# Hybrid decoder layer on 8 cores: the S5 branch of each 512-token tile computed inside the FFN of the tile before, in chunks of 8 tokens instead of ahead of all tiles in chunks of 16

## What was changed

The prologue keeps only the half ahead, the block of keys and values, and the sample tokens (18 blocks). The first state is a weighted sum over 32 chunks of 16, in four parts, instead of a scan. The core's own tokens are handled per tile: the S5 work of tile 0 stands in the attention of tile 0, that of tile t+1 in `F` and `Dn` of tile t. It uses chunks of 8 tokens (64 a tile), and the transposed activations that the tile has anyway. The tables (`wb`, `tt`, `wd`) go to DRAM in the prologue and come through the weight ring, like `w_u`, the qkv weights and `w_glu`; the ring has 62 parts a tile instead of 50, 61 of them full. The sigmoid of the gate becomes a tanh of half the argument. Rows are read in their natural order. Prologue casts are 24 parts instead of 20.

```diff
@@ ring
-    wst = din("wst", [50, 128, 2048]); ...
+    wst = din("wst", [56, 128, 2048]); ...
+        for i in range(3):
+            wtake("qk", 0, i)
+        wtake("wu", 0, 0); wtake("wu", 0, 1); wtake("wb", 0, 0); wtake("wb", 0, 1)
+        for hh in range(2):
+            wtake("tt", 0, hh); wtake("wd", 0, hh)
+        wtake("glu", 0)
@@ prologue, order of TensorE and ScalarE
-        order += [("usT", 0), ("uTo", 4), ("uTo", 5), ("uTo", 6), ("uTo", 7)]
-        order += [("V", 1, 0), ("K", 3), ("V", 1, 1), ("V", 1, 2), ("V", 1, 3)]
-        order += [("Y", 0), ("Y", 1), ("Vs", 0), ("Y", 2), ("Y", 3), ("Ys", 0)]
-        order += [("Z", 0), ("Z", 1), ("G", 0), ("Z", 2), ("G", 1), ("Z", 3), ("G", 2), ("Zs", 0), ("G", 3), ("Gs", 0)]
+        order += [("usT", 0), ("V", 0), ("V", 1), ("B", 3), ("V", 2), ("kv0T", 0), ("K", 0), ("K", 1), ("V", 3), ("K", 2), ("Vs", 0), ("K", 3)]
+        order += [("Ys", 0), ("Zs", 0), ("Gs", 0)]
@@ prologue, VectorE: weighted sums instead of scans
+            def part_sum(q):
...
+                for m in range(4):
+                    sc(e.tensor_tensor(out=va[:, m], in0=VR[:, m], in1=wr[:, m], op=ALU.mult), "rot")
...
+                sc(e.tensor_reduce(out=SR[:, 16 * q:16 * q + 16], in_=bR.rearrange("p m s c -> p (m s) c"), op=ALU.add, axis=mybir.AxisListType.X), "rot")
@@ prologue, GpSimd: tables of C for 9 powers instead of 17
-                c_r = crel[:, 4 * q:4 * q + 4, :].unsqueeze(2).broadcast_to([128, 4, 17, 16])
+                c_r = crel[:, 4 * q:4 * q + 4, :].unsqueeze(2).broadcast_to([128, 4, 9, 16])
@@ main part, TensorE
+            def s5_u(t, i):
+                key = ("U2", t, i)
+                ps = ps_open(e, key)
+                w = [w_ready(e, ("wu", t, m)).rearrange("p (k c) -> p k c", c=256) for m in range(2)]
+                e.wait_ge(S["xT1"], xT_no[t, 3] + 1)
+                at = actT[:, :, 0:512].rearrange("p k (c s) -> p k s c", s=8)
+                for o in range(2):
+                    for kc in range(8):
+                        for m in range(2):
+                            ins = e.matmul(ps[64 * m:64 * m + 64, 256 * o:256 * o + 256], lhsT=at[:, kc, 1 + 2 * i - o], rhs=w[m][:, kc, :], start=(kc == 0), stop=(kc == 7), tile_position=(0, 64 * m))
+                ins.then_inc(ps_sem(key), 1)
+            def s5_v(t, q):      # 16 matmuls of 64 outputs, 64 columns
...
+            def s5_y(t, hh):
...
+                for i in range(4):
+                    for m in range(2):
+                        for g2 in range(2):
+                            e.matmul(ps[g2][64 * m:64 * m + 64, 128 * i:128 * i + 128], lhsT=uT2[:, 8 * hh + 2 * i + g2, 64 * m:64 * m + 64], rhs=wt[:, m, 2 * i + g2, :],
+                                     start=(i == 0), stop=False, tile_position=(0, 64 * m))
+                    for ri in range(2):
+                        for m in range(2):
+                            for g2 in range(2):
+                                ins = e.matmul(ps[g2][64 * m:64 * m + 64, 128 * i:128 * i + 128], lhsT=Hp2[64 * g2:64 * g2 + 64, ri, 8 * m + 4 * hh + i, 0:64], rhs=wd[64 * g2:64 * g2 + 64, m, i, ri, :],
+                                               start=False, stop=(i == 3 and ri == 1), tile_position=(64 * g2, 64 * m))
...
+            def s5_glu(t):
...
+                    for kc in range(4):
+                        ins = e.matmul(ps, lhsT=w[:, kc, ct * 128:(ct + 1) * 128], rhs=zTb2[:, kc, :, :].rearrange("p c s -> p (c s)"), start=(kc == 0), stop=(kc == 3))
@@ def F, TensorE, between the steps ft of the FFN
+                    if ti < 3:
+                        if ft in (2, 3):
+                            s5_u(ti + 1, 2 * ft - 4)
+                            s5_u(ti + 1, 2 * ft - 3)
+                        elif ft == 4:
+                            s5_uT(ti + 1, 0)
+                            s5_uT(ti + 1, 1)
+                        elif ft in (7, 17):
+                            for q in (0, 1) if ft == 7 else (2, 3):
+                                s5_v(ti + 1, q)
@@ down projection, TensorE
+                            if (hf, fgp) == (0, 1):
+                                s5_y(ti + 1, 0)
+                                s5_y(ti + 1, 1)
+                            elif (hf, fgp) == (1, 0):
+                                s5_zT(ti + 1, 0)
+                                s5_zT(ti + 1, 1)
+                            elif (hf, fgp) == (1, 1):
+                                s5_glu(ti + 1)
@@ main part ahead of tile 0, TensorE
             q_turn((0, 4))
+            for i in range(4):
+                s5_u(0, i)
             scores_half(0, 0)
             scores_half(0, 1)
+            s5_uT(0, 0)
+            s5_uT(0, 1)
             for j in range(4):
...
+                if j in (0, 2):
+                    s5_v(0, j)
+                    s5_v(0, j + 1)
                 p_turn(j)
                 weighted(j)
...
+            s5_y(0, 0)
+            s5_y(0, 1)
+            s5_zT(0, 0)
+            s5_zT(0, 1)
+            s5_glu(0)
             for ti in range(4):
                 M(ti)
@@ casts after the prologue: into the attention of tile 0
-            for n in range(20, 24):
+            for n in range(24, 32):
                 cast(e, n)
```

More of the change, by code:

```diff
@@ L162, in build, with whome, wtake @@
         wfree = {}
-        def wtake(key):
+        home = {}
+        def whome(*name):
+            home[name] = len(home)
+        for i in range(3):
+            whome("qk", i)
+        whome("wu", 0); whome("wu", 1); whome("glu")
+        for dg in range(4):
+            whome("g1", dg); whome("g2", dg); whome("b", dg)
+        for hf in range(2):
+            whome("o", hf, 0); whome("o", hf, 1)
+        for fg in range(11):
+            whome("fg", fg); whome("fu", fg)
+        for hf in range(2):
+            for g in range(6):
+                whome("fd", hf, g)
+        NCAST = len(home)
+        assert NCAST == 56
+        whome("wb", 0); whome("wb", 1); whome("tt", 0); whome("wd", 0); whome("tt", 1); whome("wd", 1)
+        def wtake(*key):
             n = len(wslot)
@@ L167, in wtake, with whome_of @@
             wparts[key] = 16 * (n // 8 + 1)
+        def whome_of(key):
+            return home[(key[0],) + key[2:]]
+        for i in range(3):
+            wtake("qk", 0, i)
[3 more added lines that the diff above has]
+        wtake("glu", 0)
         for ti in range(4):
+            more = ti < 3
             for dg in range(4):
-                wtake(("g1", ti, dg)); wtake(("g2", ti, dg)); wtake(("b", ti, dg))
+                wtake("g1", ti, dg); wtake("g2", ti, dg); wtake("b", ti, dg)
             for hf in range(2):
-                wtake(("o", ti, hf, 0)); wtake(("o", ti, hf, 1))
+                wtake("o", ti, hf, 0); wtake("o", ti, hf, 1)
+            if more:
+                for i in range(3):
+                    wtake("qk", ti + 1, i)
             for fg in range(11):
-                wtake(("fg", ti, fg)); wtake(("fu", ti, fg))
+                if more and fg == 1:
+                    wtake("wu", ti + 1, 0); wtake("wu", ti + 1, 1)
+                if more and fg == 3:
+                    wtake("wb", ti + 1, 0)
+                if more and fg == 8:
+                    wtake("wb", ti + 1, 1)
+                wtake("fg", ti, fg); wtake("fu", ti, fg)
             for hf in range(2):
                 for g in range(6):
-                    wtake(("fd", ti, hf, g))
+                    if more and (hf, g) == (0, 4):
+                        for hh in range(2):
+                            wtake("tt", ti + 1, hh); wtake("wd", ti + 1, hh)
+                    if more and (hf, g) == (1, 4):
+                        wtake("glu", ti + 1)
+                    wtake("fd", ti, hf, g)
         wkeys = list(wslot)
@@ new lines, in build @@
+        UTR = carve([128, 16, 64]); UTI = carve([128, 16, 64])
+        Rtab = carve([128, 16, 64])
+        CARR = carve([128, 16]); CARI = carve([128, 16]); R8 = carve([128, 16])
+        kR = carve([128, 16]); kI = carve([128, 16])
+        AHEAD = apos["o"]
+        mkn = carve([128, 256], BF16); mk0 = carve([128, 256], BF16)
+        smask = carve([128, 16]); sk8 = carve([128, 8]); sk8s = carve([128, 1])
+        xs_f = [carve([128, D]) for _ in range(4)]
+        apos["o"] = 0
+        WB = carve([128, 2, 16, 2, 128], BF16)
@@ L350, in build @@
             elif step[0] == "Vs":
[L351 to L354, removed]
+                bank.take("Vs", 7)
             elif step[0] == "Ys":
@@ L357, in build @@
                 bank.take(("ys", 1), 5)
[L358 to L363, removed]
             elif step[0] == "Zs":
-                bank.take("zs", 0)
+                bank.take("zs", 6)
             elif step[0] == "Gs":
-                bank.take("gs", 4)
+                bank.take("gs", 7)
         def x_src(x):
@@ new lines, in ssm_sp @@
+            kdv = kd.rearrange("(b m) (g h) f -> b h (m g) f", b=2, h=16)
+            for hh in range(2):
```

(143 more changed lines are left out.)

866 lines of the change are left out of this document (428 added, 438 removed).

## The computation

```python
# per layer, x (4, 4096, 1024) for the prompt, (128, 1, 1024) for the sample
h = rms_norm(x, norm1_g)
proj = h @ w_in                       # q 512 | k 128 | v 128 | u 512 | merge gates 2 x 1024
attn_out = sliding-window attention (128 keys, 8 heads, 2 kv heads, rotary, sinks)
# S5 branch: 32 groups of 16 channels, one 64-dim complex diagonal state per group
h_t = lambda_bar * h_{t-1} + B_bar u_t          # scan over positions
y_t = Re(C h_t) + d * u_t
z = gelu(y);  ssm_out = z * sigmoid(z @ w_glu + b_glu)
merged = sigmoid(g1) * (attn_out @ w_branch_attn) + sigmoid(g2) * (ssm_out @ w_branch_ssm)
x = x + merged @ w_out
x = x + (silu(h2 @ w_ffn_gate) * (h2 @ w_ffn_up)) @ w_ffn_down     # h2 = rms_norm(x); D_FF 2816
y = rms_norm(x, norm_f_g)             # also k/v of the last 128 tokens and the last S5 states
```

## The kernel as it stood

| | |
|---|---|
| time, median of 3 (range) | 1255.88 us (1252.79 to 1258.31) |
| profiled execution: its span, slowest core | 1257.1 us (cores 1240.4 to 1257.1) |
| TensorE busy, matmuls | 1027.6 us (82%) |
| VectorE, ScalarE, GpSimd busy | 668.0, 522.8, 235.1 us |
| DMA | 186.67 MB, mean 148 GB/s |
| mean granted TensorE clock of the eight cores | 0.911 to 0.925 |

### Profiler output for the unedited kernel

One profiled execution on the slowest core, in us unless ns is written; L12 is line 12 of the kernel. 1 busy time (PEld: TensorE's weight loads), 2 busy tenths in 40 slices (PEclk: granted clock), 3 DMA queues, 4 the chain that ended last, 5 costly groups with the idle time before them and its releaser, 6 DMA issues.

```text
span 1257.1 us, 21375 instructions; the slowest of 8 cores (1240.4 to 1257.1 us)
## 1 busy us (share of the span) xinstructions
PE 1027.6 (82%) x6399; PEld 565.6 (45%) x6486; DVE 668.0 (53%) x1308; ACT 522.8 (42%) x1099; POOL 235.1 (19%) x199
## 2 busy tenths in 40 slices
PE   2877665193758759999999999999999989789995
PEld 1445433162323325444445444444544458368842
DVE  4894278984334335564555565456555454334433
ACT  4877653085454226441445453063644133222202
POOL 0577385001033010311010121010021101000000
PEclk9898896596757879999999999999999999889998
DMA  8567814998937997994695346484343348134322
GB/s 242 146 130 147 151 36 74 107 179 181 152 68 174 161 178 199 177 183 171 187 272 145 105 134 173 157 244 144 123 131 121 122 164 254 51 118 152 128 92 69
DMA packets 56590, 186.67 MB, mean 148 GB/s; under 512 B 12160, under 2 KB 18464, under 8 KB 55296
## 3 DMA queue, kind: packets, MB, share of 16 engines
q1 hardware_dynamic: 43008, 128.88, 34.8%
q0 software_dynamic: 13472, 56.42, 25.5%
HBM read 204.85 MB, written 37.03 MB: 192 GB/s over the span
## 4 chain that ended last, share of the span: by engine, by line
PE 51%; DVE 8%; ACT 6%; issue 5%; DMA 3%; POOL 2%; DVEq 0%; ACTq 0%; POOLq 0%; SPq 0%
PE ps L2156 15%; PE ps L2117 11%; PE ps L2188 10%; PE ps L2134 4%; PE vv L2000 4%; DMA arena<-wcast 3%; DVE arena L1579 3%; ACT arena L1860 2%; PE ps L2172 2%; POOL arena L1445 2%; DVE arena L1590 1%; ACT arena L1949 1%; PE ps L1990 1%; PE ps L2095 1%; PE vv L2085 1%
## 5 line engine op out<-in xcount | busy, mean ns | idle before, releaser
L2156 PE MATMUL ps<-arena 128*128 128x512 bf16 (+1 forms) x1730 | 313.0, 340 | 2.3 <-ACT arena L1910 0.7
L2156 PEld LDWEIGHTS ps<-arena 128*128 128x128 bf16 x1760 | 170.7, 98 | 132.1 <-issue 4.6
L2117 PE MATMUL ps<-arena 128*128 128x512 bf16 (+1 forms) x792 | 149.6, 345 | 14.7 <-DMA arena<-wcast 6.9
L2188 PE MATMUL ps<-arena 128*128 128x512 bf16 (+1 forms) x626 | 138.1, 379 | 0.6
L1935 ACT ACTIVATE arena<-ps 128x512 f32<-128x512 f32 (+1 forms) x110 | 56.6, 514 | 168.8 <-PE ps L2156 156.8
L1445 POOL TENSOR_TENSOR arena<-arena 128x1024 bf16<-128x1024 f32 x32 | 60.4, 1891 | 308.3 <-DVE arena L1592 308.3
L2117 PEld LDWEIGHTS ps<-arena 128*128 128x128 bf16 x800 | 79.1, 100 | 79.9 <-issue 20.7
L1722 DVE SCALAR_TENSOR_TENSOR arena<-ps,arena 128x512 f32<-128x512 f32 (+1 forms) x92 | 63.6, 691 | 92.7 <-PE ps L2188 73.5
L1694 DVE SCALAR_TENSOR_TENSOR arena<-arena,ps 128x512 f32<-128x512 f32 (+1 forms) x110 | 64.3, 585 | 84.9 <-ACT arena L1935 82.8
L1698 DVE TENSOR_TENSOR arena<-ps,arena 128x512 bf16<-128x512 f32 (+1 forms) x110 | 64.7, 588 | 63.0 <-PE ps L2156 55.0
L2188 PEld LDWEIGHTS ps<-arena 128*128 128x128 bf16 (+1 forms) x638 | 61.7, 97 | 76.3 <-issue 2.1
(11 more groups left out here) (247 smaller groups left out, 1498.1 us busy)
## 6 DMA issues: line engine op xcount, KB each, us to landing
arena<-wcast SPq DMA_DIRECT2D x192, 512.0 KB, 4.7
wcast<-wst POOLq DMA_DIRECT2D x48, 512.0 KB, 14.9
arena<-xo POOLq DMA_DIRECT2D x32, 512.0 KB, 10.8
y<-arena POOLq DMA_DIRECT2D x16, 512.0 KB, 4.6
arena<-xp SPq DMA_DIRECT2D x14, 512.0 KB, 4.8
arena<-xo SPq DMA_DIRECT2D x13, 512.0 KB, 8.2
arena<-w_u SPq DMA_DIRECT2D x1, 2048.0 KB, 13.9
arena<-kd SPq DMA_DIRECT2D x8, 256.0 KB, 12.7
```

Source lines behind the costliest of these rows:

```text
L2117: ins = e.matmul(ps[:, 0:n], lhsT=w[:, kc, dc], rhs=x[:, kc, c0:c0 + n], start=(kc == 0), stop=(kc == nk - 1))
L2156: ins = e.matmul(ps[:, 0:n], lhsT=w[:, kc, ff * 128:(ff + 1) * 128], rhs=h2T[:, kc, lc:lc + n], start=(kc == 0), stop=(kc == 7))
L2188: ins = e.matmul(ps[0:rows, :], lhsT=hT[:, fgp * 8 + kc, j * 128:j * 128 + rows], rhs=wd[kc // 4][:, kc % 4, :], start=(kc == 0), stop=(kc ...
```

## Measured

New time over old: 1.1123, so slower.

| | before | after |
|---|---|---|
| time, median (range) | 1256.77 us (1252.79 to 1258.31, 4 runs) | 1397.76 us (1396.88 to 1444.68, 4 runs) |
| ratio, 95% interval | | 1.1123 (1.1094 to 1.1152): slower by 141 us |
| span of the profiled execution, slowest core | 1257.1 us | 1395.6 us |
| TensorE, VectorE busy | 1027.6, 668.0 us | 1045.9, 707.0 us |
| DMA | 186.67 MB, 148 GB/s | 206.07 MB, 148 GB/s |

The 1444.68 us is a run in which one die ran slower; the ratio leaves it out. The page after, span in 40 slices (34.9 us each), to be set beside the same four lines of before. In these views PE is TensorE, PEld its weight loads, DVE VectorE, ACT ScalarE, POOL GpSimd, SPq the DMA queue of SyncE; L2285 is line 2285 of the kernel, x16 counts instructions, and `...` marks lines left out.

A forecast was written before the change was run, and what follows sets the result against it. It took TensorE as nearly always working from tile 0's branch matmuls and mostly idle before. 1256 us less 119 (prologue), plus 40 (tile 0) and 81 (tiles 1 to 3), less 10 (cast waits), gave 1248 us, range 1208 to 1290.

The forecast's parts named there:

- forecast 79 sooner: Ahead of tile 0's branch matmuls: prologue gain of 119 us against 40 us paid by tile 0 for its S5 work.
- forecast 71 more: In the tiles: 81 us of S5 work added to tiles 1 to 3, less 10 us of tile 0's cast-weight wait.
- the new TensorE work is 26 us a tile: Per tile: input, state and output matmuls, transposes and gate sum to 26 us; narrow matmuls 44 ns each, since two overlap.
- 11 was forecast: Per tile: the 128 input matmuls of 256 columns take 11 us, at twice the columns of the before's narrow matmuls.
- a stall of 1 us makes it 27 us a tile: Full FFNs of tiles 1 to 3: 26 us of work plus 1 us stall each, 81 us in all.
- the prologue ends at 188, a gain of 119: Prologue: sixteen of 34 blocks removed, so it ends at 188 us, 119 us sooner than the 307.5 us before.
- The 73 us behind the last projections: Prologue's end: chunk sums, remaining GpSimd tables, Toeplitz store and sample outputs take 73 us after 18 blocks end near 115.
- ahead of the main part TensorE is mostly idle: Before tile 0's branch matmuls at 389 us: TensorE mostly idle, so the change trades a thinly filled prologue against full-stretch work.
- tile 0 pays 40 us between attention and branches: Tile 0: its S5 work costs 40 us there, with VectorE and ScalarE latencies exposed at its end.
- the wait for cast weights shrinks by 10: Tile 0: the 34 us wait for cast weights shrinks by some 10 us, since more are cast ahead of it.
- The strongest other way: Casts not hidden, prologue ends at 205 us; input matmuls weight-load bound, 35 us a tile; total near 1285; slower chance 0.32.

## Looking back

### Why the prediction was wrong

It forecast 1248 us, 8 under before; the change took 1397.8, 141 over. **The main cause of the measured outcome is the S5 work inside the FFNs of tiles 0 to 2: without it the kernel took 1272.1 us, 126 less. Half of this is VectorE's state chain (the rotations, sums and scans that turn chunk inputs into states), which stands ahead of the FFN's own products in VectorE's list: without it alone the kernel took 1335.0 us, 63 less. The other half is about what the new matmuls keep TensorE busy, 21.1 us in each of three tiles.** The shorter prologue, which was to pay for this, bought nothing: the main part opened 39.6 us sooner, and the branch matmuls of tile 0 still came 12.3 us later.

Of the 149 us between the two changes in time, 91 lie ahead of the branch matmuls of tile 0 (forecast 79 sooner, measured 12.3 later) and 55 in the tiles (forecast 71 more, measured 126).

- **That the new TensorE work is 26 us a tile, at 44 ns for a narrow matmul of 128 columns**: right, slightly high. In tile 1 the new matmuls are busy for 21.1 us; the 128 for the inputs took 8.1 where 11 was forecast.
- **That a stall of 1 us makes it 27 us a tile**: this step failed. Tiles 0, 1 and 2 grew by 43 us each. The forecast priced only TensorE. VectorE, busy 55% of a tile before, looks free, but where in its list the chain stood was not asked. In the FFN stretch of tile 1 TensorE was idle for 14.1 us instead of 2.8, waiting above all for VectorE's rotation (8.6 us), and the granted clock was 0.94 instead of 1.00. With the chain taken out and all matmuls kept, that stretch fell from 121.5 to 102.2 us at a clock of 1.00, and the whole by 63 us, 21 a tile. The gaps and the lower clock came and went together; the narrow matmuls alone did not lower it. No run moved the chain behind the FFN's products, so that its place is what costs, and not its length, is read from the waits.
- **That the prologue ends at 188, a gain of 119**: failed, and it is the larger miss. The main part opened 39.6 us sooner, at 259.6 instead of 299.2 (the forecast counted from 307.5, which was 8 us after the opening). The 73 us behind the last projections were an estimate for tables, a store and outputs. The computing did end there: with the casts held behind the stores, the sample's outputs were through by 190 us. Its parts fit less well (the last projection ended at 127 us, not 115), so the total is in part luck. What the sum had left out is that the prologue ends with stores on the same 16 DMA engines as the weight casts. The store of the Toeplitz table (240 KB in rows of 480 bytes) took 64 us behind 12 casts and four loads, against 13.4 before. It landed in 3.6 us once the casts stood behind it, but the block still ended only when those had landed too (290.6 us, with every store done by 201).
- **That ahead of the main part TensorE is mostly idle, and that this time can be had**: misread. Before, TensorE was busy for 178.6 of the first 299 us, 60%. The change took 90 us of that out, but from 140 us to the opening DMA was busy 88% of the time after the change, against 67% before.
- **Would the gain have been kept?** Not in any order that was tried. With the casts moved out of the first block the main part opened at 200.3 us, 12 from the forecast's 188, and yet tile 0's branch matmuls started at 422.4 us instead of 401.5, and the whole took 1422.0 us. The attention waited 54 us for a sample load and 37 us for weights, with DMA busy 95% of 222 us. Four ways of moving the casts took 1419.7 to 1429.6 us. That the copies themselves are the limit here is argued and not shown. From 140 us to a point 68 us behind the first branch matmuls of tile 0 (470 us in the changed kernel, 490 with the casts moved out) the DMA engines' busy time sums to 293 and 300 us in the two kernels. So, as an estimate, even without any idle time the same transfers would end near 435 us, some 35 us sooner than in the changed kernel. No run had the casts in the second block and the sample's loads ahead of them.
- **That tile 0 pays 40 us between attention and branches**: 51.9 measured, the mechanism roughly right. TensorE's busy time in this stretch grew from 52.2 to 76.4 us, and it waited 12.8 us for ScalarE and VectorE at the end of the S5 work, 37 us in all. Its waits for GpSimd grew besides, from 10.3 to 20.6 us. No run took the S5 work out of tile 0.
- **That the wait for cast weights shrinks by 10**: wrong in sign. The two waits in tile 0 sum to 49.6 us after against 33.8 in one before.
- **The strongest other way** was 1285 us, from casts that no longer hide in the shorter prologue, an end of it at 205, and input matmuls that are slow in their weight loads. Its first part is what happened, but was priced at 17 us where the opening came 72 us after 188. The matmuls were not slow. The range ended at 1290, over 100 us short.

The Trainium skill, "SBUF — State Buffer", section "Who interferes with whom", says that a VectorE instruction with two SBUF inputs contends with a GpSimd instruction that reads SBUF, and that the second to issue is blocked until the first ends. The trace agrees: the sum of two SBUF tiles took 2.12 us beside GpSimd's product of 1.90 us, and 0.42 us alone. In the FFN stretch of tile 1 this happened to three sums of the chain, each beside a GpSimd product, for 5.1 us in all over what they take alone; two of them, 1.7 us longer each, stand in the two waits of TensorE of 3.83 us. No run separated this from the chain's mere length, so how the 21 us a tile divide between them stays open beyond that.

The Trainium skill, "DMA: Bandwidth & Descriptors", section "Queues, rings and completion order", says that each DMA engine takes turns between the queues it has work for, a packet at a time. The counts of the trace fit this: in the 65 us between the issue and the landing of the Toeplitz store the engines carried 1120 packets of the store's queue and 923 of the casts' queue, near one for one, though they took 7.4% and 85.7% of the engines' time. In rows of 480 bytes the store is 512 small packets, so that many of them will have stood behind a large one. It took 59.7 us in the median for its two halves with 12 casts issued in the 34 us ahead and six just behind, 3.6 us with none. No run wrote the table in longer rows to test it.

What stays open besides: how much the shorter prologue would be worth with fewer bytes to cast; no run took casts away.

### What to carry to other kernels

Work moved into a stretch where one engine is full is not priced by that engine alone: find each other engine's place in its own ordered list where the new work stands, and ask what the full engine waits for behind it, and which engine it contends with there. Before counting a shorter prologue as a gain, look whether the DMA share is near 1 from there to the first steady stage, because background copies can then set the end, and a store cut into many small rows is slow beside them (64 us here, 3.6 us without them). Time an experiment by its stretches: all four runs that moved the casts unblocked what they were meant to (a store, a load, the opening of the main part) and lost the time elsewhere.

### What the runs showed of the hardware that was not expected

- The end of a block waited for the DMAs that GpSimd had queued: with 18 casts issued from 201.4 us and nothing else to do, the next block opened at 290.6 us, when their queue had run empty; with the casts in the next block it opened at 200.3 us.
- Matmuls of 64 outputs on alternating halves of the array overlap: 128 of 256 columns took 8.1 us, 63 ns each, where the full-width ones of 512 columns took 219 ns each in the same tile (176 in 38.6 us), which is 110 ns for 256.
- Behind TensorE's gaps of a few us the granted clock fell for a while. In tile 1 it was 0.72 of full speed in the 12 us from 795 us, of which the engine was busy 8.2 us, and 1.00 in the stretches of 12 us before and behind it. The eight matmuls behind a gap of 3.8 us took 3.57 us against 1.89 for the eight ahead of it: near the lower of the clock's two levels, 1.2 against 2.4 GHz.
- A VectorE sum of two SBUF tiles (128 x 256 fp32) took 0.42 us alone and 2.12 us beside a GpSimd product of 1.90 us.
